# First forward step of two chained long convolutions: one 128-row table product per bank, or two 64-row ones

## The chip, the cores and the metric

The kernel runs on 8 cores of one Trainium2 chip, four on each of its two dies. The cores work independently on the same program; each writes its own part of the output. The metric is the device time in microseconds (us) of the slowest core. Each core has TensorE (PE in the profile, with its weight loads as PEld), VectorE (DVE), ScalarE (ACT), GpSimd (POOL) and SyncE (SP), which only issues transfers here. TensorE has a clock with two granted levels, 2.4 and 1.2 GHz; the profile gives the share that was granted.

## The reference

One layer of a hybrid backbone over 2048 latent tokens and 128 context tokens. Half of the mixed channels (512) go through a gated recurrence, half through two chained long convolutions (Hyena); then an output projection, a gated feed-forward net with a small convolution, and norms between them. What matters here are the long convolutions:

```python
def fft_long_conv(u, k_f, bias):
    L = u.shape[1]
    U = jnp.fft.rfft(u, n=2 * L, axis=1)
    y = jnp.fft.irfft(U * k_f[None], n=2 * L, axis=1)[:, :L]
    return y + u * bias.astype(jnp.float32)

    v, x1, x2 = jnp.split(hy, 3, axis=-1)
    k_f = hyena_filter_fft(...)
    z = x1 * fft_long_conv(v, k_f[:, 0], p['hy_bias'][0])
    z = x2 * fft_long_conv(z, k_f[:, 1], p['hy_bias'][1])
```

All is in float32.

## The kernel before

The program has three stages: `in_proj` (projection, recurrence), `hyena` (the convolutions) and the tail (output projection, feed-forward net). In the trace of the slowest core, core 5, `hyena` lies from about 577 us to about 1146 us.

`hyena` works on 512 channels in four groups of 128 (`ct`), each with two convolutions after one another (`order` 0 and 1): eight turns. The 4096-point transform of a turn is done as two steps of 64 points. In its first forward step PE does this:

- Stage `turn_rows`, four batches j: each takes every 16th token of v or z (128 channels on the partitions, 128 tokens) and transposes it, four times (q), into one bank of PSUM (L1322). ACT copies the bank to `rows` (L1461), 128 tokens on the partitions. A partition holds 4 token positions by 32 residues.
- Stage `first`, eight batches j: `rows` of one `turn_rows` batch (j // 2) is the moving operand, 512 columns wide, and a 128x128 table is the stationary one (L1328). There are two tables, `first_t[:, 0]` and `first_t[:, 1]`; table j % 2 has nonzero entries for half of the 128 rows only. Both products of a pair (j = 0 and 1, and so on) read the same `rows`. ACT copies each bank to one of four send buffers (L1468, `hy_sent`), and issues its transfer to DRAM (L1452). SP fetches it back in another layout (L1254, `hy_spectrum`).
- Stage `second` (L1336) begins when all eight fetches have landed. Then come `back1` (L1344), `turn_pairs` (L1352, transposes) and `back2` (L1359), which gives z.

In the same turns PE also makes the spectrum of the filter for the next turn: `taps` (L1369), `f_first` (L1373, with ACT's copies L1474 and transfers L1455, L1262) and `f_second` (L1381, ACT's copies L1492 and L1493); besides small products for the context tokens (`ctx_...`) and for the late modulation (`ada`, L1433, with 32-column weights in four column groups).

The order of all this is written out by hand in lists (`CONV_FIRST`, `FILTER_FIRST`, `BOTH` and others). Every engine walks the same list, takes the stages that it has a part in, and works them off strictly in that order. Semaphores tie them together. The convolution's banks of PSUM are four (`conv_bank`), reused in the order of the list: a batch waits until the batch four places ahead of it has been copied out. The filter's banks are three (`filter_bank`). The four send buffers are reused too: ACT's copy j waits until the transfer of copy j - 4 has landed (`sent_done`).

In turns 1 to 6 the first step stands in the list as turn_rows 0, turn_rows 1, taps 0, first 0, first 1, turn_rows 2, taps 1, first 2, first 3, turn_rows 3, first 4 to first 7; then f_first 0, a context transpose, taps 2, f_first 1, taps 3 and so on. Taps 3 needs the bank of f_first 0, hence ACT's copy L1474 of it. Turns 0 and 7 have no taps in the first step.

Of the kernel before, what the change touches and what calls it, by code (L numbers as in the profile page):

```python
# [13 lines left out]
P = 128  # L14
D_MODEL = 1024
KM = D_MODEL // P
SEQ_LAT, SEQ_CTX = 2048, 128
T = SEQ_LAT + SEQ_CTX
# [27 lines left out]
POS = POS_LAT + POS_CTX  # L46
# [106 lines left out]
TILE_WORDS = KM * P  # L153
EARLY_WORDS = 2 * (TT - DIRECT) * TILE_WORDS
EARLY_AT = {}
for _name, _width in (("hidden", POS), ("w3", 2 * P), ("filter_first_table", P), ("v", T), ("first_table", 2 * P),
                      ("ctx_rolled_table", 2 * P), ("ctx_back_table", 2 * P), ("ctx_rows", P), ("gates", T), ("rows", 16 * P),
                      ("ctx_forward_table", 4 * P), ("ctx_y", 2 * P), ("wada_late", KM * P), ("decay", POS),
                      ("second_table", 32 * P), ("back1_table", 32 * P), ("ctx_tmp", 2 * P)):
    _at = max((at.stop for at in EARLY_AT.values()), default=0)  # L160
    EARLY_AT[_name] = slice(_at, _at + _width)
# [973 lines left out]
def hyena(nc, sem, d, keep, finished):  # L1135


    with ExitStack() as ctx:
        def sb(name, shape, dt=F32):
# [6 lines left out]
        hidden, decay, w3 = early["hidden"], by_position(early["decay"]), by_position(early["w3"])  # L1146
        f_first_t = early["filter_first_table"]
        first_t, second_t, back1_t, ctx_inv, ctx_rolled, rows, ctx_y, ctx_tmp = (by_position(early[q]) for q in (
            "first_table", "second_table", "back1_table", "ctx_back_table", "ctx_rolled_table", "rows", "ctx_y", "ctx_tmp"))
        ctx_fwd = early["ctx_forward_table"].rearrange("p (h r n) -> p h r n", h=2, r=2)  # L1150
        v, gates, ctx_rows = (early[q] for q in ("v", "gates", "ctx_rows"))
        z = sb("hy_z", [P, T])
# [34 lines left out]
        params, ident = keep["params"], keep["ident"]  # L1187
# [24 lines left out]
        with nc.Block() as block:  # L1212
# [79 lines left out]
            def _(pe):  # L1292
                def batch(stage, j, ct, order, turn, f_turn):
                    if (stage, j) in CONV_CHAIN:
                        at = CONV_CHAIN.index((stage, j))
                        bank = conv_bank[:, at % 4, :]
# [5 lines left out]
                    elif (stage, j) in FILTER_CHAIN:  # L1302
                        at = FILTER_CHAIN.index((stage, j))
                        bank = filter_bank[:, at % 3]
# [9 lines left out]
                    four = lambda t: t.rearrange("p (q c) -> p q c", q=4)  # L1314
                    if stage == "turn_rows":
# [3 lines left out]
                        else:  # L1319
                            pe.wait_ge(out["back2"], turn * 4 + j // 2 + 3)  # L1320
                        for q in range(4):
                            last = pe.transpose(four(bank)[:, q], (v, z)[order][:, 4 * j + q:SEQ_LAT:16], ident[:])  # L1322
                    elif stage == "first":

                        pe.wait_ge(out["turn_rows"], turn * 4 + j // 2 + 1)
                        if j == 0:
                            pe.wait_ge(first_loaded, 16)
                        last = pe.matmul(bank, first_t[:, j % 2], rows[:, j // 2 * 4:j // 2 * 4 + 4]  # L1328
                                         .rearrange("p s c -> p (s c)"), start=True, stop=True)
                    elif stage == "second":  # L1330

# [2 lines left out]
                        for q in range(4):  # L1334
                            g = 4 * j + q
                            last = pe.matmul(four(bank)[:, q], second_t[:, g], spectrum[:, g], start=True, stop=True)  # L1336
                    elif stage == "back1":
# [4 lines left out]
                        for q in range(4):  # L1342
                            g = 4 * j + q
                            last = pe.matmul(four(bank)[:, q], spectrum[:, g], back1_t[:, g], start=True, stop=True)  # L1344
# [747 lines left out]

def slot_b(j, q, i):

    return 16 * (2 * (j % 2) + q) + 4 * (j // 2) + i


def unit_root(x, n):
# [3 lines left out]
def latent_tables():  # L2102

    b = np.arange(64)
    first, filter_first = np.zeros((32, 4, 2, 32, 2, 2)), np.zeros((64, 2, 32, 2, 2))
    for k in range(32):
        re = unit_root(b * k, 64).real
        im = unit_root(b * k, 64).imag if k else unit_root(b * 32, 64).real
        for q in range(4):
            first[:, q, q // 2, k, 0, q % 2], first[:, q, q // 2, k, 1, q % 2] = re[:32], im[:32]  # L2110
        for q in range(2):
            filter_first[:, q, k, 0, q], filter_first[:, q, k, 1, q] = re, im
    second = np.zeros((32, 2, 64, 2, 64))
    back1 = np.zeros((32, 2, 64, 2, 64))
    for k in range(1, 32):
        w = unit_root(b * k, 4096)[:, None] * unit_root(np.outer(b, b), 64)
        second[k, 0, :, 0], second[k, 1, :, 0], second[k, 0, :, 1], second[k, 1, :, 1] = w.real, -w.imag, w.imag, w.real
        w = w.T
        back1[k, 0, :, 0], back1[k, 1, :, 0], back1[k, 1, :, 1], back1[k, 0, :, 1] = w.real, w.imag, w.real, -w.imag

    w = unit_root(32 * b, 4096)[:, None] * unit_root(np.outer(b, np.arange(32)), 64)
    second[0, 1, :, 0, :32], second[0, 1, :, 1, :32] = w.real, w.imag
    back1[0, 0, :32, 1], back1[0, 1, :32, 1] = 2 * w.real.T, 2 * w.imag.T
    second[0, 0, :, 0, 32], second[0, 0, :, 1, 32] = 1, (-1.0) ** b
    back1[0, 0, 32, 0], back1[0, 1, 32, 0] = 1, (-1.0) ** b
    w = unit_root(np.outer(b, np.arange(1, 32)), 64)
    second[0, 0, :, 0, 33:], second[0, 0, :, 1, 33:] = w.real, w.imag
    back1[0, 0, 33:, 0], back1[0, 1, 33:, 0] = 2 * w.real.T, 2 * w.imag.T
    j, s, i = row_places(np.arange(P))
    second = second[:, s // 2, slot_b(j, s % 2, i)]  # L2130
    back2 = np.zeros((32, 2, 2, 32, 2))
    a = np.arange(32)
    for k in range(32):
        re = 2 * np.cos(2 * np.pi * a * k / 64) if k else np.ones(32)
        im = -2 * np.sin(2 * np.pi * a * k / 64) if k else (-1.0) ** a
        for half in range(2):
            back2[k, 0, half, :, half], back2[k, 1, half, :, half] = re / 4096, im / 4096
    return (first.reshape(P, 2, P), filter_first.reshape(P, P), second.reshape(32, P, P).transpose(1, 0, 2),
            back1.reshape(32, P, P).transpose(1, 0, 2), back2.reshape(P, 64))


# [111 lines left out]
def core_layout(core, x_lat, x_ctx, params, tail_params, first, back2, ctx_forward, ctx_back):  # L2253

    lat, ctx = rolled(core)
    x_lat, x_ctx = x_lat[lat], x_ctx[ctx]
    window = np.concatenate([x_lat[:WINDOW_LAT], x_ctx[:WINDOW_CTX]], 0)
    end = np.zeros((3, CORES))
    end[0, -core % CORES], end[1], end[2, -core % CORES] = 1, 1, -1
    end[1, -core % CORES] = 0  # L2260
    edge = [core > 0, core < CORES - 1]

    def every_partition(a):
        return np.tile(np.asarray(a, np.float32).reshape(-1), (P, 1))

    return {
        "x_rows": np.concatenate([x_lat[:WINDOW_LAT], x_ctx, x_lat[WINDOW_LAT:]], 0).reshape(TT, P, D_MODEL),
        "x_own": window.reshape(WINDOW, KM, P).transpose(2, 1, 0),
        "params": np.concatenate([params, every_partition(end)], 1),
        "tail_params": np.concatenate([tail_params, every_partition(edge)], 1),  # L2270
        "first_table": first.reshape(32, -1)[(lat[::64] // 64)].reshape(P, 2, P),
        "back2_table": back2.reshape(P, 32, 2)[:, lat[::64] // 64].reshape(P, 64),
        "ctx_rolled_table": ctx_forward[ctx, 0], "ctx_back_table": ctx_back[:, :, ctx],
    }
# [70 lines left out]
```

## Time and profile before

| | |
|---|---|
| device time, slowest core, 3 runs | 1561.58, 1564.43, 1565.41 us; median 1564.43 |
| span of the profiled execution, slowest core (5) | 1555.9 us |
| median of the runs, less that span | 8.5 us (launch and end, and the spread of runs) |
| spans of the eight cores | 1528.9 to 1555.9 us |
| PE busy | 1320.3 us, 85% of the span |
| PEld, DVE, ACT, POOL busy | 71%, 60%, 45%, 32% |
| mean granted clock of PE, core 5 | 0.911 |

How to read it: busy shares are means over stages with different limits. A matmul of float32 by float32 stands in the trace as two records (two passes), a float32 transpose as one. Matmuls are pipelined: the time that one costs the engine is the distance from its start to the next one's start, and not its own length. "idle before" tells what ended a wait; "issue" means that nothing in the trace explains it.

### The profile page before, as it was taken

What the parts mean: (1) busy time and instruction counts of PE and PEld (TensorE: products, weight loads), DVE (VectorE), ACT (ScalarE), POOL (GpSimd) and SP (SyncE); (2) the same over time, 40 slices, a digit from 0 to 9 for tenths busy, and PEclk for the clock granted to TensorE, in tenths of its full rate; (3) what the DMA queues carried; (4) which work ended last, traced back from release to release, by engine and by line L of the source; (5) the groups of instructions that cost most, each with busy time, mean ns of one, the idle gap of its engine ahead of it and who ended that gap; (6) DMA issues with size and microseconds to landing.
All of it is one profiled execution on the core that took longest, in us unless ns stands there. A gap on an engine that the chain in (4) does not pass through costs nothing. (4 is left out here: it accounts for less than half of the span.)

```text
span 1555.9 us, 20737 instructions; the slowest of 8 cores (1528.9 to 1555.9 us)
## 1 busy us (share of the span) xinstructions
PE 1320.3 (85%) x7908; PEld 1106.2 (71%) x7908; DVE 935.8 (60%) x1488; ACT 702.5 (45%) x1200; POOL 501.3 (32%) x311
## 2 busy tenths in 40 slices
PE   5688899899897956899899999999688778777797
PEld 2476687687685745778687787878577677677796
DVE  5685764775685744546354454535339788888802
ACT  4663343344334524657476565757443422222231
POOL 4343223233223200313122021313315635444474
PEclk8699999899898988999999999999879898988778
DMA  8520111111110198654849294673623122223341
GB/s 276 182 82 27 62 46 33 61 48 34 62 57 24 57 284 267 197 165 140 242 138 278 83 297 142 164 226 89 199 103 109 55 94 91 99 82 113 112 151 46
DMA packets 125458, 195.22 MB, mean 125 GB/s; under 512 B 16622, under 2 KB 87662, under 8 KB 121710
## 3 DMA queue, kind: packets, MB, share of 16 engines
q1 hardware_dynamic: 102608, 144.60, 31.1%
q10 hardware_dynamic: 22752, 49.29, 9.3%
q8 instruction: 64, 1.05, 0.3%
q14 instruction: 34, 0.28, 0.1%
HBM read 146.69 MB, written 46.96 MB: 124 GB/s over the span
## 5 line engine op out<-in xcount | busy, mean ns | idle before, releaser
L1780 PE MATMUL tail_banks<-tail_in_hi,tail_w_split 128*128 128x272 f32 (+1 forms) x656 | 172.7, 346 | 51.4 <-DVE ffn_hidden L2070 38.3
L1536 POOL TENSOR_TENSOR early<-early,home 128x512 f32<-128x512 f32 x64 | 86.3, 1352 | 340.9 <-ACT early L1484 340.7
L2031 DVE SCALAR_TENSOR_TENSOR ffn_hidden<-grid,tail_early,ffn_hidden 128x256 f32<-128x256 f32 x176 | 178.1, 1012 | 6.3
L1780 PEld LDWEIGHTS tail_banks<-tail_in_hi,tail_w_split 128*128 128x128 f32 x656 | 127.2, 213 | 61.0 <-DVE ffn_hidden L2070 45.1
L1935 POOL TENSOR_TENSOR tail_w_split<-tail_early,tail_w_split 128x1024 fp32r<-128x1024 f32 (+1 forms) x45 | 123.1, 2746 | 123.1 <-ACT tail_w_split L1860 123.1
L974 PE MATMUL in_banks<-xh_rest,in_w_hi 128*128 128x512 f32 (+2 forms) x384 | 137.7, 359 | 0.0
L974 PE MATMUL in_banks<-xl_rest,in_w_hi 128*128 128x512 f32 (+2 forms) x384 | 135.2, 352 | 0.0
L974 PE MATMUL in_banks<-xh_rest,in_w_lo 128*128 128x512 f32 (+2 forms) x384 | 135.2, 352 | 0.0
L443 ACT ACTIVATE padded<-in_banks 128x384 f32<-128x384 f32 (+1 forms) x80 | 34.0, 466 | 223.0 <-PE in_banks L974 89.1
L1586 DVE TENSOR_TENSOR hy_by_channel<-filter_bank,early 128x512 f32<-128x512 f32 x64 | 44.3, 692 | 132.7 <-PE filter_bank L1369 132.5
L1780 PE MATMUL tail_banks<-tail_in_lo,tail_w_split 128*128 128x272 f32 (+1 forms) x328 | 111.5, 340 | 0.0
L1369 PEld LDWEIGHTS filter_bank<-early 128*128 128x128 f32 x512 | 67.0, 199 | 42.9 <-issue 29.0
L1023 PE MATMUL in_norm_banks<-home,gate_w 128*128 128x512 f32 (+2 forms) x160 | 71.3, 599 | 29.1 <-ACT home L496 18.6
L1593 DVE COPY home<-filter_bank 64x512 f32<-64x512 f32 x64 | 44.4, 694 | 75.9 <-ACT home L1496 52.3
L1369 PE MATMUL filter_bank<-early 128*128 128x128 f32 x512 | 71.4, 285 | 21.4 <-PEq L330 13.4
L1911 ACT ACTIVATE ffn_hidden<-ffn_hidden 128x272 f32<-128x272 f32 x22 | 9.5, 431 | 170.5 <-DVE ffn_hidden L2031 170.5
L641 DVE COPY padded<-padded 128x2 f32<-128x2 f32 x28 | 14.3, 523 | 119.9 <-ACT padded L443 118.7
L1780 PE MATMUL tail_banks<-hidden_hi,tail_w_split 128*128 128x272 f32 x352 | 80.6, 325 | 6.9 <-POOL tail_w_split L1935 4.0
L1336 PE MATMUL conv_bank<-hy_spectrum,early 128*128 128x128 f32 x512 | 72.0, 290 | 12.0 <-DMA hy_spectrum<-swap_first_dram 8.1
L1336 PEld LDWEIGHTS conv_bank<-hy_spectrum,early 128*128 128x128 f32 x512 | 66.2, 202 | 21.0 <-issue 15.4
L1023 PEld LDWEIGHTS in_norm_banks<-home,gate_w 128*128 128x128 f32 x160 | 33.2, 216 | 65.9 <-ACT home L496 31.6
L1935 POOL TENSOR_TENSOR tail_w_split<-tail_w_whole,tail_w_split 128x1024 fp32r<-128x1024 f32 (+1 forms) x22 | 59.3, 2696 | 60.3 <-ACT tail_w_split L1860 60.3
(247 smaller groups left out, 3440.8 us busy)
## 6 DMA issues: line engine op xcount, KB each, us to landing
swap_f_first_dram<-f_sent ACTq DMA_DIRECT2D x64, 256.0 KB, 6.1
f_spectrum<-swap_f_first_dram SPq DMA_DIRECT2D x64, 256.0 KB, 6.1
swap_first_dram<-hy_sent ACTq DMA_DIRECT2D x64, 256.0 KB, 4.2
hy_spectrum<-swap_first_dram SPq DMA_DIRECT2D x64, 256.0 KB, 5.5
tail_early<-w_up_in SPq DMA_DIRECT2D x29, 512.0 KB, 3.3
in_w_whole<-w_in_in SPq DMA_DIRECT2D x20, 512.0 KB, 3.7
home<-x_rows_in SPq DMA_DIRECT2D x17, 512.0 KB, 6.7
pre_dram<-in_result SPq DMA_DIRECT2D x8, 1088.0 KB, 4.8
```

The lines of the kernel that those rows point to most:

```text
L443: last = nc.scalar.activation(padded[:, to:to + width], bank[:, first:first + width], ACT.Copy)
L641: nc.vector.tensor_copy(padded[:, at - 2:at], padded[:, at + width - 2:at + width])
L974: last = pe.matmul(by_tile(out, b), weight[:, u, k], in_block(first, rest, b, k), start=(k == 0 and j == 0), stop=(k == KM - 1 and j == 2))
L1023: pe.matmul(norm_banks[:, n % 3, :w], gate_w[:, 2 * direction + gate, :], x[:, s:s + w], start=True, stop=True).then_inc(gate_mm, 1)
L1336: last = pe.matmul(four(bank)[:, q], second_t[:, g], spectrum[:, g], start=True, stop=True)
L1369: last = pe.matmul(four(bank)[:, q], hidden[:, rt * P:rt * P + P], w3[:, f_order(order, turn)], start=True, stop=True)
L1536: nc.gpsimd.tensor_tensor(swapped[:, j % 2], swapped[:, j % 2], f_im[:, 4 * j:4 * j + 4], ALU.mult).then_inc(cross_ready, 1)
L1586: nc.vector.tensor_tensor(flat4(taps[:, j % 2]), filtered, flat4(decay[:, 4 * j:4 * j + 4]), ALU.mult).then_inc(out[stage], 1)
L1593: nc.vector.tensor_copy(to[64:128], filtered[64:128])
L1780: last = pe.matmul(out, weight[:, slot, i], value(k), start=(first and i == 0 and j == 0), stop=(final and i == tiles - 1 and j == 2))
L1935: nc.gpsimd.tensor_tensor(w_lo[:, n % SPLIT_SLOTS, :tiles], w_whole[n % WHOLE_SLOTS][:, :tiles], w_hi[:, n % SPLIT_SLOTS, :tiles].bitcast( ...
L2031: last = nc.vector.scalar_tensor_tensor(out=out, in0=source, scalar=weight, in1=out, op0=ALU.mult, op1=ALU.add)
```

## The change

The transposes become plain float32 matmuls, with 64 columns of the data as stationary operand and the identity as moving one. Each gives 64 rows of the bank; two of them, for the two halves of the partitions, take the place of one transpose. Tokens are now taken at a step of 32, so that one half of the partitions belongs to batch j even of `first`, the other to j odd. Each `first` product then reads only its 64 rows of `rows` and 64 rows of one table, in place of 128 rows of which half met zeros. The table is half as large; the numbering of slots (`slot_b`) follows the new places. The lists that set the order are unchanged.

```diff
                         for q in range(4):
-                            last = pe.transpose(four(bank)[:, q], (v, z)[order][:, 4 * j + q:SEQ_LAT:16], ident[:])
+                            for half in range(2):
+                                at = 16 * half + 4 * j + q
+                                last = pe.matmul(four(bank)[64 * half:64 * half + 64, q], (v, z)[order][:, at:SEQ_LAT:32], ident[:],
+                                                 start=True, stop=True)
                     elif stage == "first":
 
                         pe.wait_ge(out["turn_rows"], turn * 4 + j // 2 + 1)
                         if j == 0:
                             pe.wait_ge(first_loaded, 16)
-                        last = pe.matmul(bank, first_t[:, j % 2], rows[:, j // 2 * 4:j // 2 * 4 + 4]
+                        at = slice(64 * (j % 2), 64 * (j % 2) + 64)
+                        last = pe.matmul(bank, first_t[at, 0], rows[at, j // 2 * 4:j // 2 * 4 + 4]
                                          .rearrange("p s c -> p (s c)"), start=True, stop=True)
...
-    return 16 * (2 * (j % 2) + q) + 4 * (j // 2) + i
+    return 16 * (2 * q + j % 2) + 4 * (j // 2) + i
...
-        "first_table": first.reshape(32, -1)[(lat[::64] // 64)].reshape(P, 2, P),
+        "first_table": np.tile(first[lat[::64] // 64].reshape(P // 2, P), (2, 1))[:, None],
```

On PE, the first step of one of the turns 1 to 6 reads as follows before the change (L1322 turn_rows, L1369 taps, L1328 first, L1373 f_first; a row gives the output's size and how many stand in a row):

```order
L1322 MATMUL conv_bank<-ident,early 128x128 x8
L1369 MATMUL filter_bank<-early 128x128 x4
L1328 MATMUL conv_bank<-early 128x512 x2
L1322 MATMUL conv_bank<-ident,early 128x128 x4
L1369 MATMUL filter_bank<-early 128x128 x4
L1328 MATMUL conv_bank<-early 128x512 x2
L1322 MATMUL conv_bank<-ident,early 128x128 x4
L1328 MATMUL conv_bank<-early 128x512 x4
L1373 MATMUL filter_bank<-hy_by_channel,early 128x512
```

And with it, where turn_rows is L1324, taps L1373, first L1332 and f_first L1377:

```order
L1324 MATMUL conv_bank<-ident,early 64x128 x16
L1373 MATMUL filter_bank<-early 128x128 x4
L1332 MATMUL conv_bank<-early 128x512 x2
L1324 MATMUL conv_bank<-ident,early 64x128 x8
L1373 MATMUL filter_bank<-early 128x128 x4
L1332 MATMUL conv_bank<-early 128x512 x2
L1324 MATMUL conv_bank<-ident,early 64x128 x8
L1332 MATMUL conv_bank<-early 128x512 x4
L1377 MATMUL filter_bank<-hy_by_channel,early 128x512
```

Nothing has changed its place: each row of transposes has become twice as many matmuls with 64 rows of output, and the rows of `first` are as many and as large as before. ACT, DVE, POOL and SP have the same instructions in the same order; only the transfer of the table is smaller (128x128 in place of 128x256).

## Rows read from the trace of the kernel before

**Rows 1.** The page, part 2: busy tenths of PE in 40 slices of 38.9 us.

```profile
PE   5688899899897956899899999999688778777797
```

**Rows 2.** Span and mean granted clock of the slowest core.

```profile
core 5: 1555.9 us, clock 0.911
```

**Rows 3.** Windows view, core 5, turns 5 and 6.

```profile
core 5: us, PE busy (x) PEld busy (x) DVE busy (x) ACT busy (x) POOL busy (x), PEclk, DMA share, GB/s
...
946.80:1016.90 70.10, 66.14 (x496) 55.80 (x496) 32.93 (x59) 43.13 (x83) 12.07 (x12) 0.95 0.60 170
1016.90:1082.50 65.60, 62.95 (x494) 52.46 (x493) 34.67 (x59) 41.42 (x76) 15.59 (x12) 1.00 0.60 181
```

**Rows 4.** Timeline, core 5, turns 1 and 4: start, length, engine, line, count, idle before.

```profile
671.51 1.06 PE L1322 MATMUL conv_bank<-ident,hy_z 128*128 128x128 f32 x8
...
673.54 1.09 ACT L1461 ACTIVATE early<-conv_bank 128x512 f32<-128x512 f32 x2
...
674.24 1.95 PE L1328 MATMUL conv_bank<-early 128*128 128x512 f32 x4 [0.77 <-issue]
...
677.37 1.88 PE L1328 MATMUL conv_bank<-early 128*128 128x512 f32 x4
...
678.43 0.60 ACT L1468 ACTIVATE hy_sent<-conv_bank 128x512 f32<-128x512 f32 x1 [0.34 <-PE conv_bank L1328]
...
877.74 1.06 PE L1322 MATMUL conv_bank<-ident,early 128*128 128x128 f32 x8
...
883.26 1.88 PE L1328 MATMUL conv_bank<-early 128*128 128x512 f32 x4
```

**Rows 5.** Timeline, core 5, first step of turn 6.

```profile
1016.88 1.06 PE L1322 MATMUL conv_bank<-ident,early 128*128 128x128 f32 x8
...
1017.77 1.06 PE L1369 MATMUL filter_bank<-early 128*128 128x128 f32 x8
...
1018.99 1.95 PE L1328 MATMUL conv_bank<-early 128*128 128x512 f32 x4 [0.16 <-issue]
...
1022.12 1.88 PE L1328 MATMUL conv_bank<-early 128*128 128x512 f32 x4
...
1023.84 0.61 PE L1322 MATMUL conv_bank<-ident,early 128*128 128x128 f32 x4
...
1024.24 0.60 ACT L1468 ACTIVATE hy_sent<-conv_bank 128x512 f32<-128x512 f32 x1 [0.46 <-PE conv_bank L1328]
...
1030.19 0.60 ACT L1474 ACTIVATE f_sent<-filter_bank 128x512 f32<-128x512 f32 x1 [0.46 <-ACT hy_sent L1468]
...
1030.84 1.16 PE L1369 MATMUL filter_bank<-early 128*128 128x128 f32 x8 [0.18 <-ACT f_sent L1474]
```

**Rows 6.** Groups by form, core 5, 571 to 1110 us: transposes of z, first.

```profile
L1328 PE MATMUL conv_bank<-early 128*128 128x512 f32 x128 | 61.8, 610 | 6.7 <-issue 5.4 <-ACT early L1461 1.3
...
L1322 PE MATMUL conv_bank<-ident,hy_z 128*128 128x128 f32 x64 | 9.1, 275 | 0.0
```

**Rows 7.** Timeline, core 5, PE around a product with 32-column weights.

```profile
704.02 1.06 PE L1336 MATMUL conv_bank<-hy_spectrum,early 128*128 128x128 f32 x8
705.01 0.64 PE L1433 MATMUL ctx_bank<-wada_late,act_c 128*32 128x128 f32 x16
705.59 1.16 PE L1344 MATMUL conv_bank<-early,hy_spectrum 128*128 128x128 f32 x8
```

**Rows 8.** Waits of ACT, core 5, 571 to 1110 us: total, times, longest.

```profile
ACT hy_sent L1468 <- DMA swap_first_dram<-hy_sent: 14.6, 14, 2.1
```

**Rows 9.** Windows view, core 5, around two falls of the clock.

```profile
891.60:893.90 2.30, 0.20 (x1) 0.00 (x1) 0.07 (x1) 1.20 (x2) 0.00 (x0) 1.00 0.94 216
894.00:897.30 3.30, 3.30 (x13) 2.92 (x14) 1.12 (x2) 0.77 (x2) 0.00 (x0) 0.50 0.92 286
...
870.00:873.40 3.40, 3.40 (x33) 3.40 (x32) 2.05 (x5) 1.27 (x3) 0.39 (x1) 1.00 0.00 0
873.50:876.90 3.40, 3.40 (x17) 3.40 (x18) 1.70 (x3) 1.18 (x2) 0.39 (x1) 0.50 0.00 0
```

More of the change, by code:

```diff
@@ L155 @@
 EARLY_AT = {}
-for _name, _width in (("hidden", POS), ("w3", 2 * P), ("filter_first_table", P), ("v", T), ("first_table", 2 * P),
+for _name, _width in (("hidden", POS), ("w3", 2 * P), ("filter_first_table", P), ("v", T), ("first_table", P),
                       ("ctx_rolled_table", 2 * P), ("ctx_back_table", 2 * P), ("ctx_rows", P), ("gates", T), ("rows", 16 * P),
@@ L2104, in latent_tables @@
     b = np.arange(64)
-    first, filter_first = np.zeros((32, 4, 2, 32, 2, 2)), np.zeros((64, 2, 32, 2, 2))
+    first, filter_first = np.zeros((32, 2, 32, 2, 2)), np.zeros((64, 2, 32, 2, 2))
     for k in range(32):
@@ L2108, in latent_tables @@
         im = unit_root(b * k, 64).imag if k else unit_root(b * 32, 64).real
-        for q in range(4):
-            first[:, q, q // 2, k, 0, q % 2], first[:, q, q // 2, k, 1, q % 2] = re[:32], im[:32]
         for q in range(2):
+            first[:, q, k, 0, q], first[:, q, k, 1, q] = re[:32], im[:32]
             filter_first[:, q, k, 0, q], filter_first[:, q, k, 1, q] = re, im
@@ L2137, in latent_tables @@
             back2[k, 0, half, :, half], back2[k, 1, half, :, half] = re / 4096, im / 4096
-    return (first.reshape(P, 2, P), filter_first.reshape(P, P), second.reshape(32, P, P).transpose(1, 0, 2),
+    return (first.reshape(32, 2 * P), filter_first.reshape(P, P), second.reshape(32, P, P).transpose(1, 0, 2),
             back1.reshape(32, P, P).transpose(1, 0, 2), back2.reshape(P, 64))
```

## The prediction

> **What bounds the kernel now.** I read the page first. PE is busy in nine tenths or nearly so of the slices that hold the convolutions [rows 1], and the run is as long as core 5, the slowest [rows 2]. So the question is whether PE's time in this stage sets the length of a turn. The windows view by turn says yes for the turn as a whole: turn 6 takes 65.60 us with PE busy for 62.95 at full clock; turn 5 takes 70.10 at a granted share of 0.95 [rows 3]. The difference is a stretch at half clock and waits for transfers.
>
> But a turn is not bound by PE at every place. The timeline of the first step shows another master. In turn 1 the first transposes start at 671.51, and `first` 0 starts only at 674.24, after ACT's copies of turn_rows, which begin at 673.54 [rows 4]. From there ACT goes from send to send: a copy of 0.60 us, and 0.46 until the next one, in which the transfer is issued [rows 5]. The one place where ACT waits for PE is `first` 2: its copy begins at 678.43 after 0.34 us of waiting [rows 4]. From there to f_first 0 ACT is the bound, or the send buffers are: ACT waits 14 times, 14.6 us in total, for the landing of an earlier send [rows 8]. In turn 6 `first` 3 is copied at 1024.24 and f_first 0 at 1030.19, and PE, which has long issued its work, goes on with taps at 1030.84 [rows 5]. It sat idle there: 0.18 us by that row, and in turn 4 it was busy for 0.20 of 2.30 us ahead of the same taps [rows 9]. So a shorter `first` 4 to 7 on PE only lengthens this wait. The change can move the time of a turn only through the start of `first` 2; everything behind the taps is PE's and shifts with it.
>
> **The change part by part.** I write T for a turn_rows batch and F for a `first` batch. All durations are from the profiled execution, whose span is 1555.9; the median of the runs is 8.5 above, and I add the change to the median.
>
> *Prices.* A pass of 128 columns costs 0.111 us: eight transposes from 1016.88 to 1017.77 [rows 5]. A pass of 512 columns costs 0.43: four from 1022.12 to 1023.84 [rows 5]. The transposes are single records, 64 for the 64 of z [rows 6], the `first` products two records each, 128 for 64 [rows 6]. So T costs 4 x 0.111 = 0.45, a pair of F 4 x 0.43 = 1.72.
>
> *T after.* Each of its eight matmuls has two passes, so 16 passes of 128 columns. One after another they would be 16 x 0.111 = 1.78. The nearest row is the product with 32-column weights: 16 passes start from 705.01 and the next product starts at 705.59 [rows 7], 0.58 in all where 16 x 0.111 would be 1.78. Four column groups thus run beside each other (4 x 0.111 = 0.44, and the rest below). With two column halves I take half of 1.78, 0.89 per T; the ends are 0.45 (no dearer than now) and 1.78. T0 and T1 together: 1.78 in place of 0.89.
>
> *A pair of F after.* Four passes of 512 columns on two row halves. No row of before shows row halves. Side by side 0.86, one after another 1.72, and in between 1.29 if the halves can overlap by one pass only. I take 0.86, because the column groups of rows 7 did overlap, passes of a matmul included.
>
> *Changing shape.* Before the 32-column product the last pass of L1336 starts at 704.02 + 7 x 0.111 = 704.80, so the next start comes 0.21 later in place of 0.11; behind it, 0.58 less 0.44 leaves 0.14 [rows 7]. So 0.09 to 0.14 per change of shape; I take 0.09, and bound it by 0 and 0.2. A turn has nine: full, T, full, F, T, full, F, T, F, full.
>
> The Trainium skill weighs against the change here: its page "TensorEngine Tiling (Array Packing)", Key Properties, says that changing the tiling mode, not just the tile, drains the engine. By the rows the gap is 0.21 where it was 0.11; a full drain of a pass of 0.28 us would make it 0.28, so 0.17 a change. By the rule F2 would come 0.5 later than in the sum below in each turn, about 3 us in all (an estimate); the row is the one that I use.
>
> *The sum at F2, turn 1.* Before: F2 starts at 677.37 - 671.51 = 5.86 behind T0 [rows 4]. After, from the same origin: 0.09, T0 and T1 1.78, 0.09, taps 0.89, 0.09: F0 could start at 2.94 (before 2.73, held by ACT's copy). Then the pair 0.86, 0.09, T2 0.89, 0.09, taps 0.89, 0.09: F2 at 5.85. So what F gives (0.86) is what T0 to T2 take beyond ACT's cover, and the shape changes: the difference is 0.
>
> *Turns that were quicker.* In turn 6 F0 started at 2.11 and F2 at 1022.12 - 1016.88 = 5.24 [rows 5]; the new chain is not shorter than 5.85, as PE, and no longer ACT, holds F0. Loss 0.61. In turn 4 F2 came at 883.26 - 877.74 = 5.52 [rows 4]: loss 0.33. The other four turns with taps are like turn 1: 0. In turns 0 and 7 no taps stand in the chain: T0 and T1 end at 1.87 before ACT's copy frees F0, so 0.
>
> *Behind F2.* F3 to F7 and T3: before 5 x 0.86 + 0.45, now less; ACT takes one copy each 1.06 (0.60 + 0.46) whatever PE does. PE's own work per turn falls by 8 x 0.43 = 3.44, rises by 4 x 0.45 = 1.78 and by 9 x 0.09 = 0.81: 0.85 less. All of it becomes idle time ahead of taps 3, since f_first 0's copy is ACT's. Cover for the dearer T3: 1.06 of ACT's pace. No transfer moves but the sends, which follow ACT. The table's transfer is half as large, early in the program and behind other loads: 0.
>
> Sum: 0.61 + 0.33 = 0.9 slower, so 1564.4 + 0.9 = 1565.3, no change that can be told: a measurement of this kernel tells a change from none at about 0.3%, 4.7 us. With the ends of the costs: if F2 came as early as ACT could take it, 0.34 per turn [rows 4], the gain is 6 x 0.34 = 2.0 (1562.4). With shape changes at 0.14 to 0.2 and 1.29 for a pair, F2 is 6 x 0.08 + 0.43 = 0.9 later, 5.5 slower in all (1570). All costs at the dear end: 0.2 + 3.56 + 0.2 + 0.89 + 0.2 + 1.72 + 0.2 + 1.78 + 0.2 + 0.89 + 0.2 = 10.04, 4.2 later than 5.86, 25 in six turns (1590).
>
> **Rivals.**
>
> *A, slower: the clock.* PE's new idle time stands where the clock has fallen before. In turn 4, after 2.3 us with PE busy for 0.20, the granted share was 0.50 in the stretch from 894.0 [rows 9]. In turn 6 the wait at the same place was 0.18, without a fall there. Adding 0.85, and another wait of up to 1 us between F5 and F6 (F6 needs ACT's copy of T3), makes every turn look more like turn 4. A half-clock stretch behind that place costs half of its 3.4 us, 1.7, and by rows 3 a disturbed turn is 4.5 longer than turn 6, waits included. From two such falls on core 5 on it decides: 2 x 1.7 to 2 x 4.5 is 3.4 to 9, about 6 and the 0.9 above: 1571. Against it: the added idle time is spread over two places, and each is less than half of turn 4's. Chance 0.20.
>
> *B, slower: the row halves don't run beside each other.* A pair stays at 1.72, F2 comes 0.86 later, six turns, 5.2, and 0.9: 1570.5. For it: no row shows row halves of float32. Against it: rows 7. Chance 0.10.
>
> *C, slower: the column halves of T run one after another.* T0 and T1 3.56, T2 1.78: F2 is 1.78 + 0.89 = 2.7 later, 16 in all: 1581. Against it rows 7 speak plainly. Chance 0.03.
>
> *D, faster: fewer falls of the clock.* The second kind of fall stands at a turn's end: from 870.0 to 873.4 PE was busy all the time, in the part of the list that holds turn_pairs' transposes, f_second and, in odd turns, back2 products of 12 columns, and the granted share then was 0.50 until 876.9, just ahead of the next T [rows 9]. T is now plain matmuls on both halves, denser than transposes. If the stretches end sooner or one or two don't come, at 1.7 to 4.5 each: about 6 less, 1558.5. Against it: the fall begins ahead of the changed work. Chance 0.15. The Trainium skill, "TensorE: Matmul & The Clock Gate", Part 4, says that transposes don't count as busy for the clock gate; by that rule the new T would count where the old did not. Rows 9 don't contradict it, but narrow products stand in the same stretch, so they don't show it either.
>
> The change does what it says as far as PE's records go: the order has twice the transposing matmuls, and as many of the others.
>
> **How the numbers follow.** Forecast 0.52, A 0.20, B 0.10, C 0.03, D 0.15. Forecast counts as the same. A is slower by over 0.3% for 0.17 of its 0.20, B for 0.08 of 0.10, C whole, D faster for 0.15. So faster 0.15, same 0.57 (0.52 + 0.03 + 0.02), slower 0.28. The likeliest case is 1565.3, its own range 1562 to 1569. The range for all: at the upper end it takes in A and B and leaves C, at the lower end D's middle: 1557.5 to 1573.
>
> **What would show it.** Right: F0 to F1 start within some hundredths of a microsecond; T's 16 records in 0.9 us; F2 at about 5.85 behind T0 in all turns; ACT's copies from there at the old distances; PE's wait ahead of taps 3 longer by about 0.85; turns of some 65.6 us where the clock holds. Gaps of 0.2 and not 0.1 around T and F would be the rule's drain. Wrong: if F2 comes 0.4 or 0.9 later (row halves overlap partly or not), if more stretches at 0.50 stand some 16 us behind T0 (A), or fewer at the turns' ends (D), or if ACT's copy of f_first 0 comes much earlier than now, which would mean that ACT was not the bound.

## The result and the profile after

The changed kernel took 1580.01 us in the median of its runs (1573.39 to 1650.68), the kernel before 1566.51 on the same chip. The ratio of comparable runs is 1.0074, 95% interval 1.0041 to 1.0107: slower by 11.6 us. (On 8 cores some executions run at a lower clock on one die; ratios leave those out, medians don't.) In the profiled execution the slowest core is again core 5. The views that answer to [rows 2] and [rows 3], turns 5 and 6, from the changed kernel (columns as in rows 3):

```profile
core 5: 1574.7 us, clock 0.915
...
core 5: us, PE busy (x) PEld busy (x) DVE busy (x) ACT busy (x) POOL busy (x), PEclk, DMA share, GB/s
971.90:1041.50 69.60, 66.33 (x542) 56.33 (x541) 32.95 (x59) 42.97 (x83) 12.04 (x12) 0.95 0.59 171
1041.50:1108.50 67.00, 63.08 (x543) 53.06 (x541) 34.67 (x59) 41.62 (x77) 15.59 (x12) 1.00 0.60 177
```

Turn 5 has not become longer on this core (69.60, before 70.10), turn 6 by 1.4. An undisturbed turn is better read on core 4:

```profile
core 4: us, PE busy (x) PEld busy (x) DVE busy (x) ACT busy (x) POOL busy (x), PEclk, DMA share, GB/s
805.90:872.20 66.30, 63.01 (x542) 53.03 (x541) 32.94 (x59) 42.10 (x80) 12.05 (x12) 1.00 0.62 180
```

The shortest turn of any core now takes 66.3 us; before it took 65.6 [rows 3]. PE's busy time did move between the lines as intended (groups by form, core 5; the same form as rows 6): `first` 61.8 to 42.1, the transposes of z 9.1 to 17.9.

```profile
L1332 PE MATMUL conv_bank<-early 64*128 64x512 f32 x128 | 42.1, 661 | 5.3 <-ACT early L1465 4.8 <-issue 0.5
...
L1324 PE MATMUL conv_bank<-ident,hy_z 128*64 128x128 f32 x256 | 17.9, 287 | 0.0
```

To see where the time went I cut each core's span at the first T of each turn. Turn 7 ends where its last `back2` product starts. Means over the 8 cores of the two profiled executions, in us:

| | ahead of turn 0 | turn 0 | turns 1 to 6 | turn 7 | behind | sum |
|---|---|---|---|---|---|---|
| before | 577.5 | 89.3 | 408.7 | 63.4 | 404.9 | 1543.8 |
| after | 580.5 | 95.6 | 414.9 | 62.3 | 404.9 | 1558.3 |
| difference | +3.0 | +6.3 | +6.2 | -1.1 | 0 | +14.5 |

The 3.0 ahead of turn 0 lie in front of PE's first changed instruction; in the kernels of the experiments, which leave this part as it was, it took 578.2 to 583.0 (e5, e6, e4b, e1b, e7, e8) and 581.1 to 589.3 (e1 to e4, on another chip). What is left to explain is 6 us in turns 1 to 6 and 6 us in turn 0.

**The first step of a turn.** The timeline of core 5, PE, turn 1 of the changed kernel (start, length, engine, line, count, idle before):

```profile
682.32 2.09 PE L1324 MATMUL conv_bank<-ident,hy_z 128*64 128x128 f32 x32
...
684.34 1.16 PE L1373 MATMUL filter_bank<-early 128*128 128x128 f32 x8
...
685.43 1.13 PE L1332 MATMUL conv_bank<-early 64*128 64x512 f32 x4
...
686.49 1.19 PE L1324 MATMUL conv_bank<-ident,hy_z 128*64 128x128 f32 x16
...
687.61 1.16 PE L1373 MATMUL filter_bank<-early 128*128 128x128 f32 x8
...
688.70 1.13 PE L1332 MATMUL conv_bank<-early 64*128 64x512 f32 x4
```

Lengths overlap, so the starts are to be read. T0 and T1: 32 records, 2.02 us to the next start, where 16 x 0.111 is 1.78. Taps: 1.09 in place of 0.89. The pair F0, F1: 1.06 where two row halves side by side are 0.86. T2: 1.12 in place of 0.89. Taps again: 1.09. Both kinds of halves do run beside each other, but every group costs 0.20 to 0.24 more than its passes. The five add up to 1.07, and F2 starts 6.38 behind T0, not 5.85, in all undisturbed turns (those without a stretch at half clock).

**Turn 0.** It has no taps, but behind F4 to F7 the order sets one f_second batch each, so that these F stand singly. The timeline of core 5 there, PE, after:

```profile
596.24 2.05 PE L1385 MATMUL filter_bank<-f_spectrum,early 128*128 128x128 f32 x8 [7.13 <-issue]
...
598.22 2.07 PE L1332 MATMUL conv_bank<-early 64*128 64x512 f32 x2
...
600.22 2.07 PE L1385 MATMUL filter_bank<-f_spectrum,early 128*128 128x128 f32 x8
...
602.22 2.07 PE L1332 MATMUL conv_bank<-early 64*128 64x512 f32 x2
...
606.23 2.07 PE L1332 MATMUL conv_bank<-early 64*128 64x512 f32 x2
...
608.23 6.17 PE L1385 MATMUL filter_bank<-f_spectrum,early 128*128 128x128 f32 x40
```

And the same place before:

```profile
591.09 2.05 PE L1381 MATMUL filter_bank<-f_spectrum,early 128*128 128x128 f32 x8 [5.84 <-issue]
592.93 1.92 PE L1328 MATMUL conv_bank<-early 128*128 128x512 f32 x2
594.64 1.91 PE L1381 MATMUL filter_bank<-f_spectrum,early 128*128 128x128 f32 x8
596.35 1.36 PE L1328 MATMUL conv_bank<-early 128*128 128x512 f32 x2
597.54 1.05 PE L1381 MATMUL filter_bank<-f_spectrum,early 128*128 128x128 f32 x8
598.44 1.02 PE L1328 MATMUL conv_bank<-early 128*128 128x512 f32 x2
```

Before, the lengths halve within one F: the clock came back. After, group follows group every 2.0 us, a single F with half of the array's rows idle. The windows view of core 5 gives the clock there (first the 20.4 us behind the fall, then what follows; PE resumed its work at 596.24, and the 14.86 us from there on are busy without a pause):

```profile
590.70:611.10 20.40, 14.86 (x43) 9.71 (x44) 5.24 (x10) 6.75 (x13) 0.00 (x0) 0.50 0.68 168
611.10:616.00 4.90, 4.90 (x45) 4.90 (x43) 4.77 (x7) 4.57 (x8) 0.00 (x0) 0.98 0.33 97
```

Both kernels have a fall some 10 us behind the first T, within a wait of PE of 5 to 7 us. It lasted 6.8 us on all eight cores before, 17.1 to 20.5 on all eight after. The part of it that lies in the wait costs nothing, so I count from the wait's end: the clock came back behind it by 3.3 to 5.9 us before and by 14.4 to 17.1 us after. In the mean of the cores PE was busy in the fall for 4.3 us before and for 15.7 after. Half of these 11.4 us is lost, 5.7, and the wait is 0.7 longer; together that is turn 0's 6.3, roughly.

Rival A's falls in turns 1 to 6 did not come: 14.9 us of half clock per core before, 16.2 after. Some 16 to 19 us behind T0, where it expected them, two began before and two after, all cores together.

### The profile page after: what moved, and what is told of

Read it like the earlier page. It is cut to its first block and busy times, and to the rows that moved or that the text cites. A ratio compares the mean times of both kernels' runs of the same rounds, so it can differ in the third digit from the quotient of the medians.

```text
span 1574.7 us, 21505 instructions; the slowest of 8 cores (1538.9 to 1574.7 us)
## 1 busy us (share of the span) xinstructions
PE 1325.5 (84%) x8292; PEld 1112.5 (71%) x8292; DVE 934.5 (59%) x1488; ACT 703.2 (45%) x1200; POOL 503.5 (32%) x311
## 5 line engine op out<-in xcount | busy, mean ns | idle before, releaser
L1784 PEld LDWEIGHTS tail_banks<-tail_in_hi,tail_w_split 128*128 128x128 f32 x656 | 126.4, 212 | 62.3 <-DVE ffn_hidden L2074 48.7
L1373 PEld LDWEIGHTS filter_bank<-early 128*128 128x128 f32 x512 | 67.2, 199 | 44.8 <-issue 29.5
L1373 PE MATMUL filter_bank<-early 128*128 128x128 f32 x512 | 72.9, 288 | 21.6 <-PEq L330 13.6
L1385 PE MATMUL filter_bank<-f_spectrum,early 128*128 128x128 f32 x512 | 77.9, 303 | 7.1 <-issue 7.1
L1385 PEld LDWEIGHTS filter_bank<-f_spectrum,early 128*128 128x128 f32 x512 | 70.9, 215 | 12.4 <-issue 10.9
```

The lines of the kernel that those rows point to most:

```text
L1373: last = pe.matmul(four(bank)[:, q], hidden[:, rt * P:rt * P + P], w3[:, f_order(order, turn)], start=True, stop=True)
L1385: last = pe.matmul(four(bank)[:, q], second_t[:, 4 * j + q], f_spectrum[:, 4 * j + q], start=True, stop=True)
L1784: last = pe.matmul(out, weight[:, slot, i], value(k), start=(first and i == 0 and j == 0), stop=(final and i == tiles - 1 and j == 2))
```

## The experiments

Two theories for the two places, each against a rival. S: a change of shape on the array costs 0.2 us, not 0.09, and turns 1 to 6 follow F2; rival: T or F as such are dearer. H: single F on half of the rows keep the clock at half in turn 0; rivals: the new transposes, the drains at the changes of shape, or the new table and its loads.

Kernels e1 to e4 ran on one chip, e5, e6, e4b and e1b on another occasion, e7 and e8 on a third, each time beside the kernel before. e1 and e2 have no ratio, as too few of their executions were comparable; from them I use single stretches of the profiled execution.

**e2: the transposes alone.** The kernel before, with T as 64-column matmuls:

```diff
-  last = pe.transpose(four(bank)[:, q], (v, z)[order][:, 4 * j + q:SEQ_LAT:16], ident[:])
+  for half in range(2):
+      at = 1024 * half + 4 * j + q
+      last = pe.matmul(four(bank)[64 * half:64 * half + 64, q],
+                       (v, z)[order][:, at:1024 * half + 1024:16], ident[:], start=True, stop=True)
```

> The kernel before, with the transposes alone done as pairs of 64-column matmuls with the identity (same tokens in the same places, first products on 128 rows as before). Theory S (a change of the array's shape costs about 0.2 us and not 0.09): up to first 2 there are T0 T1, taps, first pair, T2, taps, so 5 changes to or from 64 columns ahead of first 2: 2 x 0.2 around T0 T1, 2 x 0.2 around T2; first 2 starts 1.78 + 0.2 + 0.89 + 1.72 + 0.2 + 0.89 + 0.2 + 0.89 = 6.8 us behind T0, 0.9 later than before, undisturbed turns take 66.6, turn 0 stays near 89.3 (theory H: all first products use 128 rows). Time 6 x 0.9 = 5.4 more than before, 1570. By my prediction's price of 0.09 first 2 would come at 6.4. Rival R: if the half-clock time of turn 0 came from the turns-as-matmuls, turn 0 takes 94 to 97 here too.

F2 came at 7.07 behind T0 and an undisturbed turn took 67.6 us. The fall in turn 0 lasted 3.4 to 6.8 us on seven cores, and on one there was none. Turn 0 took 91.6 us in the mean, two cores with another 40 us at half clock included. So the new transposes don't hold the clock down. PE's timeline on core 3:

```profile
685.83 2.13 PE L1324 MATMUL conv_bank<-ident,hy_z 128*64 128x128 f32 x32
687.88 1.16 PE L1372 MATMUL filter_bank<-early 128*128 128x128 f32 x8
688.88 1.88 PE L1331 MATMUL conv_bank<-early 128*128 128x512 f32 x4
690.69 1.28 PE L1324 MATMUL conv_bank<-ident,hy_z 128*64 128x128 f32 x16
691.90 1.16 PE L1372 MATMUL filter_bank<-early 128*128 128x128 f32 x8
```

Taps lie between a change and none (F is on the full array): 1.00, half of the extra. F at full size, behind taps: 1.81 where four passes are 1.72, again one change and half of the extra. The price seems to stand at each edge of a group, 0.1 on either side of a change. The expected 6.8 for F2 adds only three of the four changes ahead of it; four of 0.2 give 6.97. T2 took 1.21 where its passes and edges are 1.09, and this 0.1 isn't explained. The turn was 1 us longer than I expected, since here PE also reaches F4 too late: ACT's copy of F4 began 11.21 behind T0 in place of 9.47.

**e3: the row halves alone.** The changed kernel with the transposes of before; its output isn't the reference's, as the columns then reach the table in another order.

```diff
-  for half in range(2):
-      at = 16 * half + 4 * j + q
-      last = pe.matmul(four(bank)[64 * half:64 * half + 64, q], (v, z)[order][:, at:SEQ_LAT:32], ident[:], ...)
+  last = pe.transpose(four(bank)[:, q], (v, z)[order][:, 4 * j + q:SEQ_LAT:16], ident[:])
```

> The changed kernel with the transposes of before (each of 128 tokens at a step of 16), so that only the first products on row halves are new. Its first products meet the tokens in another order than their table expects, so the output differs; the work is the same. Theory S: ahead of first 2 three changes of shape (into the pair, out of it, into first 2): T0 T1 0.89, taps 0.89, ACT's copy frees first 0 at 2.73, pair 0.86 + 0.2, T2 0.45, taps 0.89, 0.2: first 2 at 5.3, 0.5 earlier than before, ACT then the bound, so its copy 0.34 earlier and undisturbed turns 65.3 (65.6 before). Theory H: turn 0 as slow as in the changed kernel, 94 to 97 us. Time: -2 + 6, about 1569 to 1572. Rival R: turn 0 as before (89.3) and 1564.

The ratio was 1.0045 (0.9991 to 1.0099). Turn 0 had 20.5 us of half clock on all eight cores and 96.1 us in the mean: the row halves alone bring that loss. The turns behind it gain: F2 at 5.42, undisturbed turns 65.3 us. PE on core 5:

```profile
683.25 1.06 PE L1322 MATMUL conv_bank<-ident,hy_z 128*128 128x128 f32 x8
684.15 1.06 PE L1370 MATMUL filter_bank<-early 128*128 128x128 f32 x8
685.97 1.22 PE L1329 MATMUL conv_bank<-early 64*128 64x512 f32 x4 [0.77 <-issue]
687.12 0.72 PE L1322 MATMUL conv_bank<-ident,hy_z 128*128 128x128 f32 x4
687.68 1.06 PE L1370 MATMUL filter_bank<-early 128*128 128x128 f32 x8
688.66 1.13 PE L1329 MATMUL conv_bank<-early 64*128 64x512 f32 x4
689.72 0.71 PE L1322 MATMUL conv_bank<-ident,hy_z 128*128 128x128 f32 x4
```

From T to taps there is no change, 0.90. T2 behind F: 0.56 in place of 0.45. Taps ahead of F: 0.98 in place of 0.89. F with a change on either side: 1.06 in place of 0.86. The same price per edge, 0.1.

**e1 and e1b: pairs in turn 0.** The changed kernel, with F4 to F7 of turn 0 in pairs:

```diff
-  if stage == "first" and j >= EARLY_SECOND:
-      batch(*FILTER_SECOND[j - EARLY_SECOND], 0, 0, None, 0)
+  if stage == "first" and j >= EARLY_SECOND and j % 2:
+      batch(*FILTER_SECOND[j - EARLY_SECOND - 1], 0, 0, None, 0)
+      batch(*FILTER_SECOND[j - EARLY_SECOND], 0, 0, None, 0)
```

> The changed kernel, but in turn 0 the filter's second-step products stand behind each pair of first products (first 4, first 5, f_second 0, f_second 1, first 6, first 7, f_second 2, f_second 3) in place of behind each single one. In turn 0 of the changed kernel the granted clock stayed at a half for 17 to 20.5 us behind the wait (6.8 before) and the turn took 95.6 us in the mean of the cores (89.3 before). Theory H (a first product alone uses 64 of 128 rows, and the clock doesn't come back while such single ones alternate with the others): the halves run side by side again, turn 0 comes back to 88 to 91 us in the mean, half-clock time in it 10 to 14 us a core, and the kernel takes 1568 to 1575. Rival R (the longer half clock comes from the turns-as-matmuls, or from a later wait, or is chance): turn 0 stays at 94 to 97 us and the time at about 1578. Turns 1 to 6 stay as in the changed kernel by both.

> The kernel after with the filter's second steps of turn 0 behind pairs of F, a second time and beside the others on one chip. If single F on 64 rows are the cause: 3 to 7 us of half clock behind the wait of turn 0, turn 0 at 86 to 92 us, undisturbed turns 66.4 us, ratio 1.001 to 1.004. If only the longer turns count and turn 0 stays at 96: ratio 1.007.

In e1 the first fall lasted 3.4 to 10.2 us and turn 0 took 91.8 in the mean of the cores; without two cores that had another 40 us at half clock there it is 90.4. In e1b it was 6.8 to 10.2 us and 89.9; the ratio was 1.0033 (0.9995 to 1.0071), where the kernel after had 1.0074 (1.0041 to 1.0107); the intervals overlap, so it is turn 0 itself that shows the gain. Undisturbed turns stayed at 66.3 to 66.4.

**e4 and e4b: the full array in turn 0.** The changed kernel; F in turn 0 on 128 rows, with zeros in the table for the other half.

```diff
-  at = slice(64 * (j % 2), 64 * (j % 2) + 64)
-  last = pe.matmul(bank, first_t[at, 0], rows[at, j // 2 * 4:j // 2 * 4 + 4]
+  at = slice(64 * (j % 2), 64 * (j % 2) + 64) if turn else slice(0, P)
+  last = pe.matmul(bank, first_t[at, j % 2], rows[at, j // 2 * 4:j // 2 * 4 + 4]
```

> The kernel after, but in turn 0 each F runs on all 128 rows of the array again, with zeros in the rows of the other half; turns 1 to 7 as in the kernel after. Same result as the reference. If the 64-row F is what kept the clock at half in turn 0: 3 to 7 us of half clock after the wait on every core, turn 0 at 89 to 92 us against 96, turns 66.4 us with F2 at 6.38 us behind T0, and so about 4 to 5 us above the kernel before (ratio 1.002 to 1.004). If something else in the kernel after (its table, its loads) keeps it down: 17 to 20 us of half clock again and a ratio of 1.007.

The fall lasted 3.4 to 6.8 us on all cores, turn 0 took 91.1 in the mean; the ratio was 1.0046 (1.0017 to 1.0076), above what I expected, though its interval holds that. In the earlier run e4 the table was float64 by mistake, so that the chip read it as other numbers. Its fall was as short (3.4 to 6.8 us); its ratio, 0.997 (0.9917 to 1.0024), is not used, since that output was not a number.

**e5 and e6: halves with pairs, and a control.** e5 is e3 with the edit of e1, with an output that isn't the reference's for the reason told at e3; e6 is the kernel before with that edit.

> The row halves of the first step (F) with the whole transposes (T) of the kernel before, and in turn 0 the filter's second steps set behind pairs of F, so that an even and an odd F stand together. The output is not the reference's, since the order of the columns in the table belongs to the other transposes. If single F on 64 rows are what kept the clock at half in turn 0: half clock after the wait of turn 0 for 3 to 7 us on every core and turn 0 at 86 to 92 us (not 96), F2 at 5.42 us behind T0 as in the run with halves only, undisturbed turns 65.3 to 65.7 us, in all level with the kernel before or up to 3 us faster (ratio 0.998 to 1.001). If the half rows keep the clock down even in pairs: 15 to 20 us of half clock again and a ratio of 1.004.

> The kernel before with nothing changed but the place of the filter's second steps in turn 0: two of them behind each pair of F instead of one behind each F. Control for the experiments that set pairs. If the order of turn 0 alone costs or gives nothing: half clock after its wait for 3 to 7 us, turn 0 within 1 us of the kernel before, turns 65.6 us, ratio 0.999 to 1.001. If the pairs themselves are worth or cost something in turn 0, turn 0 moves by more than 1 us here as well, and that must be taken off from the runs with pairs.

e6: 0.9985 (0.9949 to 1.0021), turn 0 at 89.6, first fall 3.4 to 6.8 us; pairs by themselves are worth nothing. e5: 0.9975 (0.9946 to 1.0005), first fall 6.8 to 10.2 us, turn 0 at 87.8, F2 at 5.41 and undisturbed turns of 65.4. The row halves thus cost nothing once they stand in pairs and the transposes stay whole. The interval doesn't make it a gain, and it computes something else.

**e8: full rows, but as many changes of shape.** As e4b, with each F of turn 0 as two 64-column matmuls:

```diff
+  for half in range(2):
+      last = pe.matmul(bank[64 * half:64 * half + 64], first_t[:, j % 2, 64 * half:64 * half + 64],
+                       rows[:, j // 2 * 4:j // 2 * 4 + 4].rearrange("p s c -> p (s c)"), ...)
```

> The kernel after, but in turn 0 each F runs on all 128 rows (zeros in the rows of the other half) as two 64-column matmuls side by side: as many changes of shape around each single F as in the kernel after, yet no matmul on 64 rows. Same result as the reference. If it is the half of the rows standing idle that keeps the clock at half: 3 to 7 us of half clock after the wait and turn 0 at 89 to 92 us. If it is the drains at the changes of shape: 14 to 20 us of half clock and turn 0 at 94 to 97 us. Turns 1 to 7 as in the kernel after by both, 66.4 us undisturbed, F2 at 6.38 us.

The first fall lasted 3.4 to 6.8 us on seven cores, and on one there was none; turn 0 took 89.3 us; ratio 1.0054 (1.0022 to 1.0086). So the changes of shape don't hold the clock down here; the same F does so with half of the rows idle, and doesn't on all 128 rows. The windows view, 35 us from the first T of turn 0, core 5 each: before, after, e3, e4b, e8, e5 (the column ahead of the last two is the granted clock).

```profile
577.70:612.70 35.00, 26.20 (x144) 19.79 (x143) 13.83 (x22) 19.75 (x38) 0.00 (x0) 0.90 0.88 252
```

```profile
581.60:616.60 35.00, 27.46 (x161) 19.38 (x160) 10.57 (x17) 17.37 (x30) 0.00 (x0) 0.71 0.74 191
```

```profile
580.90:615.90 35.00, 25.62 (x113) 17.45 (x111) 11.44 (x19) 18.13 (x34) 0.00 (x0) 0.71 0.70 192
```

```profile
584.00:619.00 35.00, 28.12 (x194) 21.16 (x194) 13.84 (x22) 20.02 (x38) 0.00 (x0) 0.95 0.82 240
```

```profile
576.80:611.80 35.00, 28.47 (x208) 20.32 (x208) 13.84 (x22) 19.96 (x38) 0.00 (x0) 0.90 0.93 279
```

```profile
580.10:615.10 35.00, 25.82 (x151) 19.36 (x150) 14.54 (x23) 19.86 (x39) 0.00 (x0) 0.90 0.94 287
```

Of these six, 0.71 stands where F is single and on 64 rows, 0.90 or more elsewhere; e7, below, has such F too and 0.80. PE's busy time doesn't tell them apart: after has 27.46 of 35 us, more than before or e5.

**e7: whole transposes as plain matmuls.** The changed kernel with T as four 128-column fp32 matmuls; output not the reference's, for the reason told at e3.

```diff
-  for half in range(2):
-      ...
+  last = pe.matmul(four(bank)[:, q], (v, z)[order][:, 4 * j + q:SEQ_LAT:16], ident[:], start=True, stop=True)
```

> The kernel after (F in row halves, same table), with each transpose T as four whole 128-column fp32 matmuls with the identity in place of eight 64-column ones. The output is not the reference's, since the rows then stand in another order than the table's. It keeps three changes of shape ahead of F2 (those around F) and drops three (those around T). If the price sits in the changes of shape around T, F2 comes at about 5.4 us behind T0 as with the transposes of before, and undisturbed turns take 65.6 us. If the price sits in T being a plain fp32 matmul rather than a transpose, F2 is at 6.4 us or later (T near 1.8 us would put it at 9 us) and undisturbed turns at 66.4 us or more. Turn 0 has single F on 64 rows and so again 17 to 20 us of half clock after its wait and about 95 us, by both.

Neither side of this was met: F2 at 8.37, undisturbed turns 68.7, ratio 1.0105 (1.0063 to 1.0147). A pass of such a T took 0.22 us, twice a pass of taps of the same shape (its weight loads, PEld, took 0.31 us each, those of taps 0.19), so the run doesn't price the changes by its total. Its timeline does (core 2, PE):

```profile
734.92 3.65 PE L1322 MATMUL conv_bank<-ident,early 128*128 128x128 f32 x16
738.41 1.06 PE L1370 MATMUL filter_bank<-early 128*128 128x128 f32 x8
739.39 1.13 PE L1329 MATMUL conv_bank<-early 64*128 64x512 f32 x4
740.45 2.01 PE L1322 MATMUL conv_bank<-ident,early 128*128 128x128 f32 x8
742.30 1.06 PE L1370 MATMUL filter_bank<-early 128*128 128x128 f32 x8
743.28 0.70 PE L1329 MATMUL conv_bank<-early 64*128 64x512 f32 x2
```

T0, T1 with no change at either side: 3.49, 16 x 0.218. T2 behind F: 1.85 = 8 x 0.218 + 0.10. Taps ahead of F: 0.98. Between T and taps, plain matmuls of one shape, there is nothing. In turn 0 the first fall lasted 13.7 us on four cores and 17.1 on two, and there was none on the two others, where I had expected 17 to 20 on all. Core 5, 35 us from the first T:

```profile
578.20:613.20 35.00, 31.64 (x140) 23.35 (x139) 12.50 (x20) 18.96 (x36) 0.00 (x0) 0.80 0.87 241
```

The slower T leave a shorter wait here, 1.0 to 3.2 us, and it was 1.0 and 1.3 on the two cores without a fall (1.1 on one that fell). Single F on 64 rows thus don't bring the fall, but where the clock fell there, they kept it down. Counted from the end of the wait, it came back after 14.0 to 17.6 us on all 22 cores of the kernel after, e3 and e7 that had the fall, and within 6.1 us on every core of the other kernels.

**The turn follows F2.** The shortest of the 13 to 28 turns per kernel (turns 1 to 6, all cores) that had no stretch at half clock, where F2 came within 0.1 us of the same place behind T0:

| | changes of shape ahead of F2 | F2 behind T0 | undisturbed turn |
|---|---|---|---|
| e3, e5 | 3 | 5.42 | 65.3, 65.4 |
| before, e6 | 0 | 5.86 | 65.6 |
| after, e1b | 6 | 6.38 | 66.3 |
| e2 (F4 late too) | 4 | 7.07 | 67.6 |
| e7 | 3 | 8.37 | 68.7 |

Left out are turns whose F0 and F2 came earlier. In e5 they fit: F2 at 4.80, turn 64.7. In the kernel before and in e6 they don't: F2 at 5.24, and the shortest still took 65.7 and 65.6, no less than with F2 at 5.86. There the time won was lost again behind F2; there are only two such turns in each.

## Why the prediction was wrong

I predicted 1565.3 us and no change; measured against the same runs of before it was 11.6 us more, 1576.0 on the scale of the forecast, outside the range of 1557.5 to 1573.

*The bound of the turn: right.* The turn moved with F2. From before to after F2 came 0.52 later and a turn was 0.7 longer; from before to e3 it came 0.44 earlier and a turn was 0.3 shorter. ACT's copies behind F2 kept their distances: F2's at 7.53 and F4's at 10.09 behind T0, before 6.92 and 9.47, both 0.6 later. One term built on this bound isn't borne out: my sum charged turn 6 with 0.61 for losing its early F2 (5.24), but that turn had been no shorter than others with F2 at 5.86, as told below the table.

*The halves side by side: right.* Neither B nor C came. T's 16 passes take 0.89 and a pair of F 0.86, without their edges.

*The price of a change of shape: this step failed.* I took 0.09 out of bounds of 0 to 0.2, by one gap of [rows 7], and it comes to 0.2: 0.1 ahead of the first matmul of the new shape and 0.1 behind it. In the changed kernel the second pair of T0's records started 0.21 behind the first and the later ones 0.11 apart. [Rows 7] held the second gap too, and I didn't read it: behind the 32-column product L1344 x8 took 1.16, ahead of it L1336 x8 took 1.06. With that tenth the two changes there cost 0.10 + 0.14 + 0.10 = 0.34, 0.17 each, and not 0.09. My sum had six such changes, 0.54; measured were 1.07, from T0's start, so without the tenth ahead of T0. This makes F2 0.53 late. The copy of F2 is another 0.1 later, as F2 now runs beside F3, and the turn grows by 0.7 us, some 4 us in six turns. The rule of the Trainium skill that I had weighed and set aside, "TensorEngine Tiling (Array Packing)", Key Properties (a change of the tiling mode drains the engine), was the better guide: my estimate by it was 0.17 a change and about 3 us in all, and the traces show 0.20 and about 4, though half of it stands behind the first matmul of the new shape and not ahead of it, where the estimate had put the whole.

*"In turns 0 and 7: 0": this step failed for turn 0.* I looked only at T and F0 there, where ACT's copy indeed covers, and not at F4 to F7, which f_second separates in this turn alone. Singly, a half-row F saves nothing (at half clock 2.0 us from start to start, two passes of 0.86 and the edges) and keeps the granted clock at half: 6.3 us in turn 0, more than in six turns together by the undisturbed ones. e3 showed it with the row halves alone; e1b, e4b and e8 took it away by three ways.

*Rival A* named the clock as the danger, but at another place (ahead of taps 3, where the extra wait did come, 1.24 us from the last record to taps 3 in the median in place of 0.55, and no extra fall did) and by another cause (idle time rather than half-idle rows). *Rival D* didn't come: half clock in turns 1 to 6 went from 14.9 to 16.2 us.

*The sum.* About 4 us in the turns' first steps and 6 in turn 0 are 10 of the 11.6. The rest of the table, some 2 us in turns 1 to 6 beyond the 4, 3.0 ahead of turn 0 and -1.1 in turn 7, isn't told from the scatter of one profiled execution each. By the totals, e1b, e4b and e8, which have the turns' loss alone, are 0.33%, 0.46% and 0.54% slower, 5 to 8 us, a little more than 4; the intervals of all three hold 0.3%. They also overlap with that of the kernel after, so that turn 0's part rests on the traces and not on the totals.

## What to carry to other kernels

Count a change of the array's shape at 0.2 us on the engine, 0.1 on either side of it, and lay groups of one shape together before you split a matmul into halves: here nine changes in a turn used up what the halves saved. Half-row matmuls paid only in pairs here; look through the order for every place where one may stand alone, above all behind a wait, where the clock is at half already. And ask which start the stage's length follows: of 0.85 us that PE was to save per turn, nothing could be gained behind the start of F2.

## What the runs showed of the hardware

The clock can stay at half while PE is busy: from 596.24 on PE was busy for 14.86 us without a pause at a granted share of 0.50, in turn 0 of the kernel after, with single F on 64 rows between full matmuls. With the same F on 128 rows (e4b), or in 64-column halves on 128 rows (e8), the clock was back 2.9 to 5.2 us behind the wait's end.

Neighbours of one shape but with different weights cost nothing at the border (3.49 = 16 x 0.218 and 0.90 = 8 x 0.112), a change of the number of rows or columns costs 0.1 on each side of it, whichever way it goes.

A transpose of 128 columns took 0.11 us, the two 64-column matmuls in its place 0.22 side by side, and one plain 128-column matmul of the same data 0.44, two passes of 0.22. Why such a pass is twice as long as one of taps, which has the same shape, wasn't settled. Its weights are the data, every 16th token, and loading them took 0.31 us in place of 0.19; no run sets the two apart.
